# Two sample units on TensorE: numerators together, state updates in two slots

## What was changed

Two units (`kc` and `kc + 1`) now share one order of steps: cast, cast, numerators of both (a new step `num`) with the state update of the first right behind, and the update of the second in a later place. The gaps of the four entries add up to those of two units before (24.8 us, 22.8 us in the last head). On SyncE, the load of an even unit stands at a cast as before; that of an odd unit now stands in the step of the second update, ahead of its store. The arithmetic is the same, and so are the buffers.

```diff
--- before.py
+++ after.py
@@ -64,8 +64,9 @@
     for h in range(4):
         jobs += [(3.5, ("q", h, 3, 2), [("preA", h)]), (3.5, None, [("preB", h)]), (3.5, None, [("preC", h)])]
         for r in range(4):
-            for kc in range(4):
-                jobs += [((LASTP if h == 3 else PERIOD) - 6.0, None, [("cast", h, r, kc)]), (6.0, None, [("unit", h, r, kc)] + [("fin", h)] * (r == 3 and kc == 3))]
+            for kc in (0, 2):
+                jobs += [(2 * (LASTP if h == 3 else PERIOD) - 20.0, None, [("cast", h, r, kc)]), (6.0, None, [("cast", h, r, kc + 1)]),
+                         (6.0, None, [("num", h, r, kc), ("unit", h, r, kc)]), (8.0, None, [("unit", h, r, kc + 1)] + [("fin", h)] * (r == 3 and kc == 2))]
         jobs.append((7.0, None, [("post", h)]))
     due = 0.0
 
@@ -84,7 +85,7 @@
         s.extend(sides)
         if jobs and due >= jobs[0][0]:
             gap, after, what = jobs[0]
-            if any(x[0] == "X" for x in sides) and what and what[0][0] in ("cast", "unit"):
+            if any(x[0] == "X" for x in sides) and what and what[0][0] in ("cast", "num", "unit"):
                 return
             if after is None or after in s:
                 s.extend(what)
@@ -794,15 +795,19 @@
                         pe.wait_ge(s_kps, h + 1)
                         b = take(("ns", h), nxt())
                         pe.matmul(ps[b][0:16, :], lhsT=rowmb[:], rhs=kp_s[:], start=True, stop=True).then_inc(s_full[b], 1)
+                    elif kind == "num":
+                        _, h, r, kc0 = step
+                        pe.wait_ge(s_qm, h * 4 + r + 1)
+                        for kc in (kc0, kc0 + 1):
+                            u = h * 16 + r * 4 + kc
+                            pe.wait_ge(s_c0b, u + 1)
+                            for g in range(4):
+                                ins = pe.matmul(ps[7][32 * g:32 * g + 32, :], lhsT=qm[r % 2][:, kc, 32 * g:32 * g + 32], rhs=C0b[u % 2][:, g, :],
+                                                start=False, stop=(r == 3 and kc == 3), skip_group_check=True)
+                            ins.then_inc(s_fnum, 1)
                     elif kind == "unit":
                         _, h, r, kc = step
                         u = h * 16 + r * 4 + kc
-                        pe.wait_ge(s_c0b, u + 1)
-                        pe.wait_ge(s_qm, h * 4 + r + 1)
-                        for g in range(4):
-                            ins = pe.matmul(ps[7][32 * g:32 * g + 32, :], lhsT=qm[r % 2][:, kc, 32 * g:32 * g + 32], rhs=C0b[u % 2][:, g, :],
-                                            start=False, stop=(r == 3 and kc == 3), skip_group_check=True)
-                        ins.then_inc(s_fnum, 1)
                         pe.wait_ge(s_kj, h * 4 + r + 1)
                         for g in range(4):
                             b = take(("C0", u, g), nxt())
@@ -1697,13 +1702,16 @@
                     elif kind == "unit":
                         _, h, r, kc = step
                         u = h * 16 + r * 4 + kc
+                        if kc % 2 == 1 and u + 2 < 64:
+                            sp.wait_ge(s_c0s[(u + 2) % 3], 16 * ((u + 2) // 3))
+                            c0_load(u + 2)
                         for g in range(4):
                             sp.wait_ge(*drained(("C0", u, g)))
                         sp.dma_start(out=Cs[u], in_=C0f[u % 3][:].rearrange("p g v -> p (g v)")).then_inc(s_c0s[u % 3], 16)
                     elif kind == "cast":
                         _, h, r, kc = step
                         u = h * 16 + r * 4 + kc
-                        if 3 <= u + 2 < 64:
+                        if kc % 2 == 0 and 3 <= u + 2 < 64:
                             sp.wait_ge(s_c0s[(u + 2) % 3], 16 * ((u + 2) // 3))
                             c0_load(u + 2)
                     elif kind == "post":
```

## The computation

```python
def mlstm_chunk_step(carry, inp):
    C0, n0, m0 = carry
    q, k, v, ig, lf = inp
    ...
    num = jnp.einsum('bhts,bhsd->bhtd', s, v) + inter_w[..., None] * jnp.einsum('bhvk,bhtk->bhtv', C0, q)
    ...
    C_new = decay[..., None, None] * C0 + jnp.einsum('bhs,bhsv,bhsk->bhvk', w, v, k)
```

## Where the time went without the edit

| what | value |
|---|---|
| time, median of 3 runs | 2241.38 us (2241.32 to 2247.37) |
| time of the profiled execution | 2242.02 us |
| span of the slowest core in it | 2240.5 us |
| spans of all cores | 2220.6 to 2240.5 us |
| granted TensorE clock, all cores | 0.987 to 0.991 of full speed |
| busy: TensorE, VectorE, ScalarE, GpSimd | 96%, 35%, 28%, 5% |
| state load, issue to landing, median | 6.5 us |
| state store, issue to landing, median | 7.2 us |
| numerators (line 803), first and last start | 491.8 and 1433.7 us |
| TensorE's waits for a cast ahead of a numerator | 18.4 us in 2 waits, the longest 14.5 us |
| start of the yTc reload, which waits for pool steps | 1482.8 us |

### One profiled run, no edit

How to read it: one execution, slowest core, us unless ns; L and a number is a source line. 1 busy time by engine, 2 the same in 40 slices (tenths; PEclk the granted TensorE clock), 3 DMA queues, 4 the chain that set the end, 5 groups by cost and what they waited for, 6 DMA issues and landing times.

```text
span 2240.5 us, 36958 instructions; the slowest of 8 cores (2220.6 to 2240.5 us)
## 1 busy us (share of the span) xinstructions
PE 2142.0 (96%) x13296; PEld 1157.2 (52%) x13338; DVE 793.6 (35%) x1554; ACT 630.7 (28%) x1020; POOL 119.6 (5%) x220
## 2 busy tenths in 40 slices
PE   3999999999999999999998987999999999999998
PEld 2666554544444444544444444556666666666543
DVE  3422421146243743246232654732221212222225
ACT  4444331045322542046312742211111111111112
POOL 0100001100000000000000010000000000000000
PEclk9999999999999999999999998999999999999999
DMA  9989849947785878467764498764343344343646
GB/s 242 238 181 200 164 106 166 166 125 249 248 232 162 226 264 247 93 185 221 256 181 86 163 208 211 203 167 98 63 75 66 67 69 73 62 70 58 157 88 244
DMA packets 84687, 357.24 MB, mean 159 GB/s; under 512 B 10258, under 2 KB 18194, under 8 KB 62866
## 3 DMA queue, kind: packets, MB, share of 16 engines
q0 software_dynamic: 39552, 139.64, 36.2%
q1 hardware_dynamic: 40210, 197.94, 25.6%
q10 hardware_dynamic: 4752, 17.30, 2.5%
HBM read 395.45 MB, written 95.29 MB: 219 GB/s over the span
## 4 chain that ended last, share of the span: by engine, by line
PE 83%; DMA 10%; DVE 3%; issue 2%; ACT 2%; DVEq 0%; SPq 0%; POOL 0%; ACTq 0%; POOLq 0%
PE ps L510 73%; PE ps L869 5%; DMA s_KV<-ckT 3%; DMA s_W<-w_kv 2%; DMA Cs<-s_C0f 2%; DMA s_xt<-xm 1%; PE ps L517 1%; PE ps L764 1%; PE ps L803 1%; PE ps L809 1%; PE ps L676 1%; DMA s_W<-w_out 1%; DVE s_C0f L1480 1%; DVE s_sA L1237 1%; DMA s_W<-w_in 1%
## 5 line engine op out<-in xcount | busy, mean ns | idle before, releaser
L510 PE MATMUL ps<-s_hT,s_W 128*128 128x384 bf16 x4608 | 790.8, 329 | 12.2 <-DVE s_hT L1291 8.8
L510 PEld LDWEIGHTS ps<-s_hT,s_W 128*128 128x128 bf16 x4608 | 450.6, 98 | 314.1 <-issue 25.9
L510 PE MATMUL ps<-s_W,s_hT 128*128 128x512 bf16 x2304 | 522.1, 382 | 10.6 <-DMA s_W<-w_in 9.4
L510 PEld LDWEIGHTS ps<-s_W,s_hT 128*128 128x128 bf16 x2304 | 221.3, 98 | 280.1 <-issue 29.2
L1480 DVE SCALAR_TENSOR_TENSOR s_C0f<-s_C0f,s_dsall,ps 128x512 f32<-128x512 f32 x256 | 174.1, 742 | 186.9 <-PE ps L809 186.3
L510 PE MATMUL ps<-s_W,s_hp 128*128 128x512 bf16 x1024 | 225.8, 379 | 0.0
L883 ACT ACTIVATE s_bs<-ps 128x384 bf16<-128x384 f32 x144 | 70.6, 490 | 547.5 <-PE ps L510 547.5
L1528 DVE TENSOR_TENSOR s_bt<-ps,s_bs 128x384 f32<-128x384 f32 x96 | 53.5, 557 | 324.2 <-PE ps L510 324.2
L510 PEld LDWEIGHTS ps<-s_W,s_hp 128*128 128x128 bf16 x1024 | 98.4, 98 | 118.8 <-issue 4.5
L1564 POOL DMA_DIRECT2D s_W<-w_in x112 | 62.8, 564 | 1596.2 <-PE ps L510 1471.8
L510 PE MATMUL ps<-s_yTm,s_W 128*128 128x384 bf16 x768 | 132.6, 326 | 0.0
(11 more groups left out here) (238 smaller groups left out, 1452.8 us busy)
## 6 DMA issues: line engine op xcount, KB each, us to landing
s_C0f<-sC SPq DMA_DIRECT2D x64, 1024.0 KB, 6.5
Cs<-s_C0f SPq DMA_DIRECT2D x64, 1024.0 KB, 7.2
s_W<-w_in POOLq DMA_DIRECT2D x96, 512.0 KB, 8.1
s_W<-w_in POOLq DMA_DIRECT2D x16, 2048.0 KB, 17.0
s_hp<-hps ACTq DMA_DIRECT2D x32, 512.0 KB, 6.1
s_xt<-xm SPq DMA_DIRECT2D x9, 1024.0 KB, 18.5
s_xt<-xp SPq DMA_DIRECT2D x8, 1024.0 KB, 11.9
s_KV<-ckT POOLq DMA_DIRECT2D x16, 512.0 KB, 18.7
```

Source lines behind the costliest of these rows:

```text
L510: ins = pe.matmul(out, lhsT=lhs[n], rhs=rhs[n], start=(n == 0), stop=(n == len(lhs) - 1))
```

## Expected

The prediction took TensorE to bound the kernel where the change acts. It summed 2241.4 - 3.5 (saving) + 12 to 17 (waits for casts) + 2 (loads) to about 2253 us, range 2236 to 2272.

## Measured

The edit cost 2.3% of the run time.

| | before | changed |
|---|---|---|
| time, median | 2241.38 us | 2297.8 us |
| undisturbed runs | 2240.14 to 2248.77 us | 2291.79 to 2301.71 us |
| ratio, 95% interval | | 1.0232 (1.0207 to 1.0258) |
| span of core 6 | 2240.5 us | 2285.9 us |
| granted TensorE clock of core 6, mean | 0.987 | 0.978 |

What follows compares the result with a forecast made beforehand.

Steps and rivals of the forecast that it cites:

- a second cast that comes too late: In zone rounds of the short kind, the second cast shares the numerators' group; TensorE waits some 3.5 us for busy ScalarE.
- Saving: On TensorE, a second numerator behind one of the same shape saves 0.11 us per two units, 3.5 us, no more.
- Number of places: Places where TensorE waits for the second cast: one or two in each of four zones, about five, 17 us.
- Wait in each: At such a place ScalarE finishes Cb, evicts (0.6 us), then casts (1.9 us); TensorE waits some 3.5 us.
- Clock: TensorE behind its waits: no term for a lower clock; about five waits of some 3.5 us put at 17 us.
- Loads: An odd unit's load, issued once the store before it has landed, has less room: 1 to 3 us of waits.
- The end: The units end 48 us ahead of what waits for their buffers, so their later finish costs nothing.

## Review

### Why the prediction was wrong

The forecast was 2253 us, slower, with 2272 us as its upper end; measured were 2297.8. The direction held, and so did the mechanism of a second cast that comes too late, but a loss of 12 us was forecast and 56 were measured. Two steps failed: the number of places where TensorE waits was put at about five and is nine, and the lower clock behind the waits was put at nothing and cost 14.1 us on core 6.

**The main cause.** The change makes TensorE need two casts at one point of its order, and in nine of 32 pairs no projection group stands between the second cast and that point. ScalarE works in order and has that group's eviction ahead of the cast, in six of the nine also the end of its scaling of the running state, in three a table load of 1.28 us. TensorE waits 2.6 to 4.4 us in each, 29.8 us on core 6, and then runs its next matmuls at the lower clock in eight of them, 14.1 us more. Splitting the two numerators again, with every slot and load left as the change has them, brought the ratio to the kernel before from 1.0232 down to 1.0069 and the time to 2251.0 us (2237.0 for the kernel before beside it); moving only the nine second casts earlier on ScalarE brought 1.0130 and 2266.7 us (beside 2244.2); moving only the load of the odd unit in the kernel before left it at 2242.6 beside 2244.2 us.

**Saving: right as far as timelines show.** The prediction put 0.11 us for a pair, 3.5 us in all, on one change of shape fewer. Two numerators together take 0.55 us from start to start, where each alone took 0.33. The page "TensorEngine Tiling (Array Packing)" of the Trainium skill, Key Properties, says that changing the tiling mode drains TensorE; the trace agrees, with 0.33 us for 512 columns in another mode against 0.22 in a run of one mode. No time of a whole kernel confirms the 3.5 us: in a kernel that kept the joint step out of the group of the second cast, putting the numerators apart took 4 us less, not 3.5 more, with intervals that overlap.

**Number of places: mis-sized.** A hand count of the counter that places the steps gave one or two places in a zone, "about five in all", 17 us of waits. The step list has nine, 29.8 us: two in each of heads 0 to 2 and three in head 3. In heads 1, 2 and 3 one of them stands behind the last group of the zone, outside the regular rounds that the prediction describes. The prediction had said that its count may be off by half; its sum took 12 to 17 us for the places, which gives 2252 to 2257 us with the other terms.

**Wait in each: right in size, and in part by luck.** Put at 3.5 us, from a ScalarE that still scales the running state, then evicts, then casts; the nine waits have a mean of 3.3 us. Six are made that way. In the other three ScalarE is idle until the group ends and has only the eviction and a copy ahead of the cast, which gives 2.56 us where no table load is added. The table load of 1.28 us in head 3, which the prediction doesn't have, makes the three waits there 3.84 to 4.40 us.

**Clock: left out.** The prediction priced a wait at its own length. Behind eight of the nine, the granted clock fell to 0.50 for some us, and seven groups of 3.62 us took 4.71 to 6.12, 14.1 us in all with the work behind the eighth. The trace of the kernel before had it: behind its wait of 3.90 us the clock was 0.50 from 1331 to 1333 us. With TensorE kept busy by extra matmuls in the nine places, the second numerator started as late as before, the group behind it kept its full speed in eight of the nine, and the whole was 11 to 14 us faster. This term alone is nearly as large as the 12 to 17 us that the prediction gave all places together.

**Loads: near in the sum on core 6, by a path that it read wrongly.** Put at 1 to 3 us, with a store that lands some 2 us behind the last update, a cast 10.8 us behind it (8.8 in the last head), and a longest landing of 28.1 us. Those 28.1 us are a store's; the longest load took 14.4. It is this store near the end of head 3 that makes the long wait, in the kernel before and in the changed one: the load of the buffer can't be issued until it has landed. On core 6 the two waits behind late state loads took 18.4 us before and became one of 21.5 us. In the kernels that remove the nine waits the long one grows (26.3 us on the slowest core with numerators split, 27.9 us on core 6 with the casts moved), and they stay 14 and 22.5 us above the kernel before. With the casts moved, the store takes as long as before (28.8 against 28.1 us), but ScalarE stands ready for the cast 13.9 us behind the store's issue, where it was 22.4: the change's order leaves the odd unit 16.8 us of gaps there, where the kernel before has 28.2. So the room that the prediction saw shrink is what most of this rest is due to, as traces and step list show it; no run gives the room back alone. In the changed kernel 3.6 us of 45.4 on core 6 are not in the account, some of them in slower updates behind the waits.

**The end: right.** From the reload of yTc to the last instruction the two kernels differ by 1.2 us; all is lost ahead of it.

### What to carry to other kernels

Before two operations are put together to save a change of mode, look at what each of them waits for: joined, both wait for the later input, and here at most 3.5 us of saving stood against 29.8 us of waits. When a list of steps is placed by a counter, print the list and count the places where producer and consumer fall into one slot, rather than walk it. A cast or an eviction on an engine that works in order comes no earlier than what stands ahead of it there, even when that engine is idle: move it in the order, and ask whether its input has landed by then. Price a wait of the bounding engine at more than its length, by looking at how long its next work takes.

### What the runs showed of the hardware

A pause of TensorE of 2.6 to 4.4 us, in an otherwise dense stream, was in eight of nine cases followed by a granted clock at the lower level (on core 6 each of the eight has a stretch at 0.50, one of them from 1034 to 1036 us), and a group of 16 matmuls of 128x512 then took up to 6.12 us and not 3.62. In the ninth, behind a wait of 2.97 us, the next group took 3.63 us, while the same 2.97 us cost 1.6 and 1.7 us elsewhere. With 12 full matmuls in the pause and only 0.27 us of it left idle, the clock stayed at 1.00. With 1.70 us left idle behind such matmuls it fell to 0.50 in one place, where the next group took 5.23 us, and not in another, where it took 3.63.

A load of ScalarE's function table took 1.28 us, and in head 3 it stood ahead of the eviction that the casts waited for. A store of 1 MB, 7.2 us in the median, took 28 to 30 us near the end of head 3 in the kernel before, in the changed one and in those with the numerators split and with the casts moved.
